# Differential attention's scores: three split products of 32 rows per map, in pairs, instead of one fp32 product per map

### What is the reference?

```python
DA_HEADS, DA_QK_DIM, Q_BLOCK, DEPTH_2 = 4, 32, 128, 2

def _diff_attention(q, k, v, lam, sub_g, lam_init):
    ...
    q = _rope(q.reshape(B_, S_, DA_HEADS, 2, DA_QK_DIM).transpose(0, 2, 3, 1, 4), pos)
    k = _rope(k.reshape(B_, S_, DA_HEADS, 2, DA_QK_DIM).transpose(0, 2, 3, 1, 4), pos)
    ...
    def block(args):
        qi, i = args
        s = jnp.einsum('bhmqd,bhmkd->bhmqk', qi, k).astype(jnp.float32) * scale
        t = i * Q_BLOCK + jnp.arange(Q_BLOCK)
        p = _masked_softmax(s, t[:, None] >= pos[None, :])
        a = p[:, :, 0] - lam * p[:, :, 1]
        return jnp.einsum('bhqk,bhkd->bhqd', a.astype(v.dtype), v)
```

### What does the change do?

After rope, `dq` and `dk` are no longer the end of the work. VectorE now adds into a scratch tile. ScalarE copies it to the high part in fp32r (`act_da_high`), and VectorE subtracts that to get the low part (`dve_da_low`). Each item then takes both banks first and gives six fp32r products, the two maps in turn in each of three rounds. The ScalarE copies of parts 2 and 3 stand before `act_dv(l, 0)` and before `act_dv(l, 1)`. The low parts are two new tiles of 1024 columns; the high parts lie where `dq` and `dk` lay.

```diff
@@ -395,8 +395,8 @@
     gmu = sb("gmu", 1024, at=at_a + 16384)
     gx = sb("gx", 1024, at=at_a + 16384)
     dat = sb("dat", 1024, at=at_a + 4096)
-    dq = sb("dq", 1024, at=at_a + 16384 + 4096)
-    dk = sb("dk", 1024, at=at_a + 8192)
+    d_hi = [sb("dq_hi", 1024, F32R, at=at_a + 16384 + 4096), sb("dk_hi", 1024, F32R, at=at_a + 8192)]
+    d_lo = [here(n, 1024, F32R) for n in ("dq_lo", "dk_lo")]
     DE = E5 + [sb(f"E2_{7 + i}", 512, at=at_a + 16384 + 8192 + 2048 * i) for i in range(2)] + exs[1:]
     swaps = [sb(f"swap{i}", 512, at=at_a + 16384 * i + 12288) for i in range(2)]
 
@@ -2118,15 +2118,25 @@
         else:
             t = NC_, NS_
         every = slice(0, 128)
-        if p < 2:
-            d = [(every, dq[:, p * 512:p * 512 + 512])]
-        elif p < 4:
-            d = [(every, dk[:, (p - 2) * 512:(p - 2) * 512 + 512])]
+        if p < 4:
+            d = [(every, pair(p)[1][:, :])]
         elif p < 8:
             d = [(every, nq[:, (p - 4) * 512:(p - 4) * 512 + 512])]
         else:
             d = [(every, (ks, kw)[p - 8][:, 0:512])]
         return t, d
+
+    def da_part(t, p):
+        return t[p // 2][:, p % 2 * 512:p % 2 * 512 + 512]
+
+    def act_da_high(l, p):
+        act.wait_ge(dve, ("rx", l, p))
+        nc.scalar.activation(da_part(d_hi, p), pair(p)[1][:, :], ACT.Copy).then_inc(*act.up(("rh", l, p)))
+
+    def dve_da_low(l, p):
+        dve.wait_ge(act, ("rh", l, p))
+        nc.vector.tensor_tensor(da_part(d_lo, p), pair(p)[1][:, :], da_part(d_hi, p).bitcast(F32), ALU.subtract).then_inc(
+            *dve.up(("rd", l, p)))
 
     def act_rope(l, key, p):
         act.wait_ge(pe, key)
@@ -2152,9 +2162,9 @@
         dve.wait_ge(swap_in[p % 2], (l, p))
         nc.vector.tensor_tensor(q0[:, :], q0[:, :], sin, ALU.mult).then_inc(*dve.up(("rs", l, p)))
         dve.wait_ge(dve, PREV)
-        for i, (r, d) in enumerate(dsts):
+        for r, d in dsts:
             nc.vector.tensor_tensor(d, q0[r, :], q1[r, :], ALU.add).then_inc(
-                *dve.up(("rd", l, p) if i == len(dsts) - 1 else ("rd", l, p, i)))
+                *dve.up(("rx" if p < 4 else "rd", l, p)))
 
 
     DSC, NSC = 32.0 ** -0.5, 0.125
@@ -2169,12 +2179,15 @@
             if s < 16:
                 c, b, par = DA_ITEMS[s]
                 w = (b + 1) * 128
-                for m in range(2):
-                    t = bank(("ds", l, s, m), M_SC)
-                    pe.wait_ge(dve, ("rd", l, 3))
-                    r = slice((par * 2 + m) * 32, (par * 2 + m) * 32 + 32)
-                    nc.tensor.matmul(t[:, 0:w], dq[r, c * 512 + b * 128:c * 512 + b * 128 + 128],
-                                     dk[r, c * 512:c * 512 + w], start=True, stop=True).then_inc(*pe.up(("ds", l, s, m)))
+                t = [bank(("ds", l, s, m), M_SC) for m in range(2)]
+                pe.wait_ge(dve, ("rd", l, 3))
+                rows = [slice((par * 2 + m) * 32, (par * 2 + m) * 32 + 32) for m in range(2)]
+                q, k = slice(c * 512 + b * 128, c * 512 + b * 128 + 128), slice(c * 512, c * 512 + w)
+                for i, (dq, dk) in enumerate(((d_lo[0], d_hi[1]), (d_hi[0], d_lo[1]), (d_hi[0], d_hi[1]))):
+                    for m, r in enumerate(rows):
+                        mm = nc.tensor.matmul(t[m][:, 0:w], dq[r, q], dk[r, k], start=i == 0, stop=i == 2)
+                        if i == 2:
+                            mm.then_inc(*pe.up(("ds", l, s, m)))
             n = s - 5
             if 0 <= n < 16 and n % 2 == 0:
                 c, b, _ = DA_ITEMS[n]
@@ -2907,12 +2920,17 @@
         act_rope(l, ("dq", l, 0), 0)
         act_rope(l, ("dq", l, 1), 1)
         act_w(("xa", l))
+        act_da_high(l, 0)
         act_xa(l, 0)
+        act_da_high(l, 1)
         act_rope(l, ("dk", l, 0), 2)
         act_xa(l, 1)
         act_rope(l, ("dk", l, 1), 3)
         act_w(("dv", l))
-        for tb in range(4):
+        act_da_high(l, 2)
+        act_dv(l, 0)
+        act_da_high(l, 3)
+        for tb in range(1, 4):
             act_dv(l, tb)
         da = act_da(l)
 
@@ -3012,9 +3030,13 @@
         dve_w(("xa", l))
         dve_rope(l, 0)
         dve_rope(l, 1)
+        dve_da_low(l, 0)
+        dve_da_low(l, 1)
         dve_w(("dv", l))
         dve_rope(l, 2)
         dve_rope(l, 3)
+        dve_da_low(l, 2)
+        dve_da_low(l, 3)
         for _ in dve_gx(l, 0):
             pass
         dve_gates(l)
```

More of the change, by code:

```diff
@@ L333, in carve, with here @@
         place = [start]
-        def here(name, cols):
-            t = sb(name, cols, at=place[0])
+        def here(name, cols, dt=F32):
+            t = sb(name, cols, dt, at=place[0])
             place[0] += (cols * 4 + 63) // 64 * 64
```

### What does the profiler show before the change?

The page is one execution under the profiler, slowest core; times in us unless marked ns, Lnnn a source line. Parts: engine busy times, 40 slices in busy tenths (PEclk is TensorE's granted clock), DMA queues, the critical chain, the costliest instruction groups (busy, mean ns, idle before and its releaser), DMA issues.

```text
span 2645.5 us, 33775 instructions
## 1 busy us (share of the span) xinstructions
PE 2613.4 (99%) x13925; PEld 2149.9 (81%) x13925; DVE 1563.1 (59%) x2805; ACT 1037.1 (39%) x1809; POOL 15.0 (1%) x43
## 2 busy tenths in 40 slices
PE   7999999999999999999999999999999999999999
PEld 5788888898888897767888889888888766888888
DVE  7766554458666366777766637653356687633334
ACT  4652343444222245664322224222234665422223
POOL 1000000000000000000000000000000000000000
PEclk9999999999999999999999999999999999999999
DMA  8255433225555234311655424633333511233222
GB/s 260 80 175 171 131 116 112 80 84 199 195 191 175 88 113 130 110 33 49 209 200 191 163 84 156 209 125 96 96 96 110 155 33 33 85 106 96 96 92 68
DMA packets 298241, 330.14 MB, mean 125 GB/s; under 512 B 13410, under 2 KB 248678, under 8 KB 298088
## 3 DMA queue, kind: packets, MB, share of 16 engines
q1 hardware_dynamic: 297716, 327.44, 38.8%
q10 hardware_dynamic: 372, 0.55, 0.1%
HBM read 319.56 MB, written 2.10 MB: 122 GB/s over the span
## 4 chain that ended last, share of the span: by engine, by line
PE 93%; DVE 5%; ACT 1%; DMA 0%; SPq 0%; issue 0%; DVEq 0%
PE bank L543 27%; PE bank L545 27%; PE bank L544 27%; PE bank L597 2%; PE bank L2536 1%; PE bank L2563 1%; PE bank L2176 1%; DVE w_lo L511 1%; DVE E L2658 1%; PE bank L571 0%; DMA mw<-in_w_mod 0%; PE bank L573 0%; PE bank L572 0%; PE bank L900 0%; PE bank L2351 0%; PE bank L587 0%
## 5 line engine op out<-in xcount | busy, mean ns | idle before, releaser
L543 PE MATMUL bank<-h_lo,w_hi 128*128 128x512 f32 (+1 forms) x2496 | 936.1, 375 | 2.6 <-DVE h_lo L742 1.5
L545 PE MATMUL bank<-h_hi,w_lo 128*128 128x512 f32 (+1 forms) x2496 | 918.5, 368 | 0.0
L544 PE MATMUL bank<-h_hi,w_hi 128*128 128x512 f32 (+1 forms) x2496 | 917.3, 368 | 0.0
L511 DVE TENSOR_TENSOR w_lo<-raw,w_hi 128x1024 fp32r<-128x1024 f32 (+1 forms) x420 | 489.1, 1200 | 373.3 <-ACT w_hi L505 373.1
L505 ACT ACTIVATE w_hi<-raw 128x1024 fp32r<-128x1024 f32 (+1 forms) x420 | 420.1, 1036 | 349.7 <-PE bank L545 335.3
L543 PEld LDWEIGHTS bank<-h_lo,w_hi 128*128 128x128 f32 x2496 | 471.0, 189 | 88.2 <-issue 7.2
L544 PEld LDWEIGHTS bank<-h_hi,w_hi 128*128 128x128 f32 x2496 | 471.2, 189 | 78.6 <-issue 4.1
L545 PEld LDWEIGHTS bank<-h_hi,w_lo 128*128 128x128 f32 x2496 | 470.2, 188 | 78.7
L543 PE MATMUL bank<-a_lo,w_hi 128*128 128x512 f32 (+1 forms) x1056 | 388.6, 368 | 0.0
L545 PE MATMUL bank<-a_hi,w_lo 128*128 128x512 f32 (+1 forms) x1056 | 384.0, 364 | 0.0
L544 PE MATMUL bank<-a_hi,w_hi 128*128 128x512 f32 (+1 forms) x1056 | 383.9, 364 | 0.0
(11 more groups left out here) (344 smaller groups left out, 2291.3 us busy)
## 6 DMA issues: line engine op xcount, KB each, us to landing
swf<-in_w_ada SPq DMA_DIRECT2D x60, 1024.0 KB, 7.6
raw<-in_ffn_w_gate SPq DMA_DIRECT2D x44, 1024.0 KB, 5.3
raw<-in_ffn_w_up SPq DMA_DIRECT2D x44, 1024.0 KB, 5.3
raw<-in_w_in SPq DMA_DIRECT2D x40, 1024.0 KB, 5.2
raw<-in_ffn_w_down SPq DMA_DIRECT2D x32, 1024.0 KB, 5.3
raw<-in_w_in SPq DMA_DIRECT2D x32, 512.0 KB, 5.3
raw<-in_ffn_w_down SPq DMA_DIRECT2D x16, 768.0 KB, 4.4
mw<-in_w_mod SPq DMA_DIRECT2D x8, 1024.0 KB, 12.0
```

The source lines that it names most:

```text
L511: nc.vector.tensor_tensor(o, r, half(w_his[place_of[i]], i, h)[0].bitcast(F32), ALU.subtract).then_inc(*w_lo.up((i, h)))
L543: nc.tensor.matmul(o, w1, al, start=start, stop=False)
L544: nc.tensor.matmul(o, w1, ah, start=False, stop=False)
L545: return nc.tensor.matmul(o, w2, ah, start=False, stop=stop)
```

### How fast was the old version?

| what | value |
|---|---|
| PE busy | 2613.4 us (99%) |
| PEld busy | 2149.9 us (81%) |
| DVE busy | 1563.1 us (59%) |
| ACT busy | 1037.1 us (39%) |
| share of the last chain | PE 93%, DVE 5%, ACT 1% |
| score products (L2176) | 128 instructions, 2 per fp32 product, median 480 ns |
| 1020 to 1080 us, stage with the items of layer 0 | PE busy 60.00, DVE 44.34, ACT 41.71 us |
| 1080 to 1125 us | PE busy 41.79, DVE 32.88, ACT 26.07 us |

### What happened to the run time?

Run time stayed within half a per cent, up by 0.20%.

The changed kernel takes 2650.51 us (median of 15 runs, 2647.55 to 2651.98), the kernel before 2645.34 us (15 runs, 2643.51 to 2646.96). The ratio is 1.0020, 95% interval 1.0012 to 1.0028: 5.2 us slower. The profiled execution of the changed kernel has a span of 2649.7 us and a mean granted clock of 0.996.

What follows compares the result with a forecast made beforehand. TensorE was taken to bound the kernel where the change acts, busy for all of 1020 to 1080 us. From 2646 us, 5 us saved by score products and 5 us of new stall gave 2646 us, range 2642 to 2655.

Steps and rivals of the forecast that it cites:

- The wait: Third dv block: ScalarE empties the first bank only after rope part 2; TensorE stalls 2.5 us per layer, 5 in all.
- Part 3 causes no second stall, since TensorE is late by then: dv blocks: the wait for part 3 of rope was expected to add no further stall, so nothing was charged.
- The gain of the products: Score products: three rounds instead of four passes save about 6 us, of which perhaps 5 us arrive.
- the fixed part: Score items: time independent of width, about 0.21 us before the change, beside 0.21 us for each 128 columns.
- within 0.2%: Whole kernel: outcome that the time stays within 0.2% of before, chance 0.74.
- slower: Whole kernel: outcome that the time grows by over 0.2%, chance 0.20.
- The strongest case against: Score products: fp32r pairs run serially or short ones slowly; some 5 us lost, about 2656 us; no separate chance given.
- the copies and subtractions would find idle time: VectorE: the low parts fall into its idle time; no cost was charged for them.

### Why was the prediction right in its range and wrong in its middle?

The forecast was 2646 us and no change, with a range of 2642 to 2655; measured were 2650.5 us, 5.2 slower than before. The main cause of the slowdown is a wait that the order of ScalarE's work puts on TensorE: the fp32r copies of the third and fourth part of rope (the keys) stand ahead of the copies that empty the `dv` banks. TensorE waits 2.4 us per layer for a bank, and in the profiled execution then runs for about 3 us at 1.2 GHz; together this delays the score products by 4.2 us per layer (19.4 us from the first `dv` product to the first score product, 15.2 before). With only these copies moved behind the emptying of the second and third block, the kernel took 2642.4 us, 8.1 us less than the changed kernel and 2.8 less than before.

- **The wait was right.** A stall of 2.5 us per layer at the third `dv` block was worked out from the end of rope part 2, one copy and the bank's emptying; it measured 2.42 and 2.41 us.
- **Its consequence was left out.** The forecast priced a wait at its own length. Behind it the granted clock was 0.50, and products of 280 columns started 0.233 us apart instead of 0.129, some 1.5 us per layer, of which about 0.9 was net (a layer in which the clock stayed full after the same wait was delayed by 3.3 us instead of 4.2). With the fp32 products kept and the copies left as the change has them, the kernel was 7.8 us slower than before (2653.0 us), where 5 was forecast.
- **"Part 3 causes no second stall, since TensorE is late by then" was wrong as a reason.** TensorE did not wait there because it had been running at 1.2 GHz; it came 0.4 us after the bank was free. With the first wait filled by 18 products that nobody reads the clock stayed full, and a wait of 0.99 and 0.52 us for part 3 came out; the time fell only to 2650.1 us. With part 3's copy moved away as well it was 2648.1 us. With part 2's copy moved and part 3's left ahead of the second bank, TensorE waited 2.90 and 3.44 us and the kernel took 2652.3 us. The step missed that the high copies of the queries delay the key's swap transfers: part 3's was complete 1.9 us later, as the traces have it; no run removed these copies alone.
- **The gain of the products had the right mechanism and the wrong size.** Three overlapping rounds in place of four passes were forecast to save 0.32, 0.26, 0.18 and 0 us per item at 512, 384, 256 and 128 columns, 6 us in all, and 5 of them to arrive. Measured: 0.17, 0.12, 0.08 and -0.06, 2.5 us in all; the kernel with the copies moved was 2.8 us faster than before. The slope came as forecast (0.89 - 0.55 = 0.34 us for 256 columns, 0.17 per 128, against 0.16). The mis-sized term is the fixed part: it was taken to fall from 0.21 us to about 0.1, with no row to say why (the columns alone, 0.05 us per 128, would have given about 4 us in all), and it is 0.2 (0.89 less four times 0.17); the first round of 512 columns takes 0.33 us until the next one starts, the later ones 0.23. Items of 128 columns take 0.48 us where about 0.42 was expected.
- **The two errors have the same sign and make up the whole miss.** The wait with what follows it was put at 5 us and measured 7.8, the gain was put at 5 and measured 2.8; together that is 5.0 of the 5.2 us. No error made up for another; the width of the range took them in. The 5.2 us are 0.20% of the time, on the border between "within 0.2%" (0.74) and "slower" (0.20), and the interval of 1.0012 to 1.0028 leaves open which of the two came.
- **The strongest case against (pairs of fp32r don't overlap) did not come.** Six serial rounds at 0.23 us would take 1.4 us, an item takes 0.89. The forecast of a slower end named the wrong term: about 2656 us for this reason, while the kernel got slower by the wait and the clock.
- **Giving the two maps in turn, which the change takes for its means, does nothing: they overlap in either order.** With the three products of one map given first and then those of the other, the kernel took 2641.5 us against 2642.4, intervals nearly the same (0.9976 to 0.9994 and 0.9979 to 0.9997). It had been expected to cost 8 us.

That the copies and subtractions would find idle time on ScalarE and VectorE held in sum: with the order mended they cost nothing that the time shows.

### What carries over to other kernels?

An operation added to an engine that is 60% idle is free only if nothing behind it in that engine's order is needed sooner; ask what the next instruction in the queue frees, and place what must wait after it. Price a wait of TensorE with what follows it: here 2.4 us of waiting cost 3.3 to 4.2, and filling it only brought out the next wait, so look for the second one in line before counting a saving twice. When fp32 is split into three fp32r products on small row groups, count the fixed part of an item as unchanged and expect a gain only from the columns (0.04 us per 128 here).

### What did the runs show of the hardware that was not expected?

- Products on different groups of 32 rows start together even when they are not neighbours in the order given: with three of map 0 followed by three of map 1, both first rounds start within 0.02 us (1015.39), and the item takes 0.90 us as with the maps in turn. The Trainium skill, "TensorE: Matmul & The Clock Gate", section "The mechanism", says that products in different row groups overlap, which agrees; it also says that matmuls start and end strictly in their order, with no reordering. The trace of this kernel differs there, and the measurement decides.
- After a wait of TensorE the lower clock came in some cases only: 2.42 and 2.41 us were followed by a granted clock of 0.50 in both layers of the changed kernel; of two waits of 2.41 us in the kernel with fp32 products one was followed by it; and so was 3.44 us but not 2.90. A wait of 1.07 us later in the layer was followed by 0.50 in both layers of the kernel before (1125.60 to 1129.00 in layer 0) and by 1.00 in both layers of the changed one. What decides it was not tried.
- The same wait with TensorE kept busy on products nobody reads left the clock at 1.00 in both layers.
